# Gate products of an RG-LRU on quarters of the TensorE array

### What is the reference?

```python
xa = causal_depthwise_conv(xa, conv_w[l], conv_b[l])
...
xb = x.reshape(B, S, N_LRU_BLOCKS, LRU_BLOCK)          # 8 blocks of 64
r = jax.nn.sigmoid(jnp.einsum('bshi,hij->bshj', xb, w_a).reshape(B, S, C) + b_a)
i = jax.nn.sigmoid(jnp.einsum('bshi,hij->bshj', xb, w_x).reshape(B, S, C) + b_x)
log_a = -LRU_C * r.astype(jnp.float32) * jax.nn.softplus(-lam.astype(jnp.float32))
a = jnp.exp(log_a)
mult = jnp.sqrt(-jnp.expm1(2.0 * log_a))
u = mult * (i * x).astype(jnp.float32)
h = a * h_previous + u       # a scan along the sequence
```

### Which lines change?

Each head's gate is a product of its own, 64x64x512, still f32, on one quarter of the array. The recurrence gate (g = 0) uses the quarters on the diagonal; the input gate (g = 1) uses the other two, so that its two heads arrive with their halves of the partitions exchanged. ScalarE therefore reads the input gate's bank with two Tanh of 64 partitions, each from one half into the other. The waits for both banks stand ahead of the first product, semaphore values follow, and the weights and the input gate's bias are laid out on the host to fit.

```diff
 def gates(s):
     cj = s % 4
     pe.wait_ge(sem("v_conv"), 4 * s + 4)
     for g in range(2):
         if s >= 1:
-            pe.wait_ge(sem("a_ri"), 2 * (s - 1) + g + 1)
+            pe.wait_ge(sem("a_ri"), 3 * (s - 1) + 2 * g + 1)
...
-        pe.matmul(bank(g), lhsT=wbd[:, g * 4 + cj, :], rhs=XC[s % 2], start=True, stop=True).then_inc(sem("t_gate"), 1)
+
+    for g in range(2):
+        for a in range(2):
+            k0, m0 = 64 * a, 64 * (a ^ g)
+            ins = pe.matmul(bank(g, 0, 512, m0, m0 + 64), lhsT=wbd[k0:k0 + 64, g * 4 + cj, m0:m0 + 64], rhs=XC[s % 2][k0:k0 + 64, :],
+                            start=True, stop=True)
+        ins.then_inc(sem("t_gate"), 1)
...
 def lru_gates(s):
...
     act.wait_ge(sem("t_gate"), 2 * s + 2)
-    act.activation(out=II[s % 2], in_=bank(1), func=AF.Tanh, scale=0.5, bias=smc(SM_HB + 4 + cj)).then_inc(sem("a_ri"), 1)
+    for a in range(2):
+        p0, q0 = 64 * a, 64 * (1 - a)
+        act.activation(out=II[s % 2][p0:p0 + 64, :], in_=bank(1, 0, 512, q0, q0 + 64), func=AF.Tanh, scale=0.5,
+                       bias=sm[q0:q0 + 64, SM_HB + 4 + cj:SM_HB + 5 + cj]).then_inc(sem("a_ri"), 1)
...
-            wbd[0:64, g, cj, 0:64] = w[2 * cj]
-            wbd[64:128, g, cj, 64:128] = w[2 * cj + 1]
+            for a in range(2):
+                m0 = 64 * (a ^ g)
+                wbd[64 * a:64 * a + 64, g, cj, m0:m0 + 64] = w[2 * cj + a]
...
-    pp_shared[:, PP_BX:PP_BX + 4] = col(b_rg_x[0], 4)
+    pp_shared[:, PP_BX:PP_BX + 4] = np.roll(col(b_rg_x[0], 4), 64, axis=0)
```

More of the change, by code:

```diff
@@ L529, in lru_ss @@
                 if b == 0:
-                    pe.wait_ge(sem("a_ri"), 2 * (4 * tc + 5) + 1)
+                    pe.wait_ge(sem("a_ri"), 3 * (4 * tc + 5) + 1)
                 for cj in range(4):
@@ L575, in scores @@
                 elif i == 0:
-                    pe.wait_ge(sem("a_ri"), 2 * NS)
+                    pe.wait_ge(sem("a_ri"), 3 * NS)
                 else:
@@ L713, in lru_gates @@
                 act.wait_ge(sem("t_gate"), 2 * s + 2)
-                act.activation(out=II[s % 2], in_=bank(1), func=AF.Tanh, scale=0.5, bias=smc(SM_HB + 4 + cj)).then_inc(sem("a_ri"), 1)
+                for a in range(2):
+                    p0, q0 = 64 * a, 64 * (1 - a)
+                    act.activation(out=II[s % 2][p0:p0 + 64, :], in_=bank(1, 0, 512, q0, q0 + 64), func=AF.Tanh, scale=0.5,
+                                   bias=sm[q0:q0 + 64, SM_HB + 4 + cj:SM_HB + 5 + cj]).then_inc(sem("a_ri"), 1)
             def lru_decay(s):
                 cj = s % 4
-                act.wait_ge(sem("a_ri"), 2 * s + 1)
+                act.wait_ge(sem("a_ri"), 3 * s + 1)
                 if s >= 2:
@@ L983, in lru_input @@
                 dve.wait_ge(sem("v_a2"), s + 1)
-                dve.wait_ge(sem("a_ri"), 2 * s + 2)
+                dve.wait_ge(sem("a_ri"), 3 * s + 3)
                 dve.scalar_tensor_tensor(out=TT, in0=II[s % 2], scalar=1.0, in1=XC[s % 2], op0=ALU.add, op1=ALU.mult).then_inc(sem("v_u"), 1)
```

### Where does the old version spend its time?

The page is one execution under the profiler, slowest core; times in us unless marked ns, Lnnn a source line. Parts: engine busy times, 40 slices in busy tenths (PEclk is TensorE's granted clock), DMA queues, the critical chain, the costliest instruction groups (busy, mean ns, idle before and its releaser), DMA issues.

```text
span 571.2 us, 11490 instructions; the slowest of 8 cores (567.7 to 571.2 us)
## 1 busy us (share of the span) xinstructions
PE 446.1 (78%) x4180; PEld 238.7 (42%) x4180; DVE 349.1 (61%) x491; ACT 338.4 (59%) x494; POOL 97.2 (17%) x92
## 2 busy tenths in 40 slices
PE   0026989488578785999999986379999999479993
PEld 0025444243333332443444432257777777324441
DVE  1578375557466688876866656458777778233443
ACT  3203567756755855666766557757888888323331
POOL 0040000000000000000000000013252434306665
PEclk9999989778868978888888878558999999779997
DMA  8999850410100533280000006090000000307895
GB/s 239 339 290 202 158 148 0 114 35 2 63 10 2 139 60 97 75 221 0 2 0 2 1 17 251 27 134 18 3 4 3 4 3 3 112 1 261 290 300 216
DMA packets 15639, 54.93 MB, mean 96 GB/s; under 512 B 1632, under 2 KB 3808, under 8 KB 13920
## 3 DMA queue, kind: packets, MB, share of 16 engines
q1 hardware_dynamic: 12816, 45.81, 24.9%
q0 software_dynamic: 2768, 8.39, 9.0%
HBM read 52.10 MB, written 10.49 MB: 110 GB/s over the span
## 4 chain that ended last, share of the span: by engine, by line
PE 55%; ACT 17%; DVE 12%; issue 7%; DMA 5%; SPq 1%; POOL 1%; POOLq 0%; ACTq 0%; DVEq 0%
PE ps L505 12%; PE ps L611 9%; PE ps L646 9%; PE ps L486 6%; PE ps L583 6%; DMA big<-w_ada 5%; PE ps L500 4%; PE ps L524 3%; ACT L722 2%; DVE big L996 2%; ACT big L666 1%; ACT big L825 1%; ACT big L722 1%; ACT big L678 1%; ACT big L723 1%
## 5 line engine op out<-in xcount | busy, mean ns | idle before, releaser
L505 PE MATMUL ps<-big 128*128 128x512 bf16 x384 | 100.2, 418 | 2.7 <-DVE big L1028 2.7
L825 ACT ACTIVATE big<-ps 128x1024 bf16<-128x1024 f32 x76 | 75.5, 1017 | 14.4 <-PE ps L583 13.6
L486 PE MATMUL ps<-big 128*128 128x512 bf16 x256 | 69.1, 429 | 11.2 <-DVE big L1028 6.8
L1089 DVE TENSOR_TENSOR big<-big 128x1024 bf16<-128x1024 bf16 x76 | 66.7, 905 | 16.8 <-ACT big L825 15.7
L611 PE MATMUL ps<-big 128*64 128x32 bf16 (+2 forms) x1784 | 72.7, 244 | 4.2 <-DVE big L1089 2.1
L505 PEld LDWEIGHTS ps<-big 128*128 128x128 bf16 x384 | 40.0, 106 | 56.0 <-issue 30.4
L646 PE MATMUL ps<-big 128*128 128x512 bf16 x256 | 58.5, 390 | 6.1 <-DVE big L1110 4.5
L611 PEld LDWEIGHTS ps<-big 128*64 128x64 bf16 x1784 | 52.6, 124 | 16.1 <-issue 12.5
L583 PE MATMUL ps<-big 64*128 64x32 bf16 (+1 forms) x984 | 51.7, 252 | 8.4 <-ACT big L825 6.9
L462 PE MATMUL ps<-big 128*128 128x128 bf16 x128 | 13.9, 299 | 52.9 <-DVE big L892 39.9
L407 POOL COPY big<-big 128x3 f32<-128x3 f32 x16 | 3.0, 186 | 279.5 <-DVE big L974 279.5
(11 more groups left out here) (111 smaller groups left out, 623.9 us busy)
## 6 DMA issues: line engine op xcount, KB each, us to landing
big<-x SPq DMA_DIRECT2D x32, 512.0 KB, 5.9
big<-w_ada SPq DMA_DIRECT2D x8, 1024.0 KB, 20.0
out<-big SPq DMA_DIRECT2D x16, 512.0 KB, 3.4
big<-w_att POOLq DMA_DIRECT2D x4, 1024.0 KB, 13.1
big<-w_ada SPq DMA_DIRECT2D x8, 512.0 KB, 4.7
big<-vscr SPq DMA_DIRECT2D x2, 2048.0 KB, 9.1
big<-w_lru POOLq DMA_DIRECT2D x8, 256.0 KB, 29.4
vscr<-big SPq DMA_DIRECT2D x1, 2048.0 KB, 13.0
```

Of the source, the lines that this page charges most:

```text
L486: ins = pe.matmul(o, lhsT=WX[g][:, cj, kc, :], rhs=hT[:, kc, tc * 512:(tc + 1) * 512], start=(kc == 0), stop=(kc == 7))
L505: ins = pe.matmul(o, lhsT=hT[:, kc, i * 128:(i + 1) * 128], rhs=W_[:, kc, :], start=(kc == 0), stop=(kc == 7))
L825: act.activation(out=Pt[pt], in_=view(ps[:, sb_ * 512:sb_ * 512 + 1], [[512, 2], [1, 512]]), func=AF.Exp, scale=0.125).then_inc(sem("a_e"), 1)
L1089: dve.tensor_tensor(out=pv, in0=pv, in1=mview, op=ALU.mult).then_inc(sem("v_p"), 1)
```

### What were the times without the change?

| | |
|---|---|
| median of 3 executions | 573.35 us (572.7 to 573.46) |
| the profiled execution's own time | 572.98 us |
| its span in the profile, slowest core | 571.2 us |
| busy TensorE matmul / VectorE / ScalarE | 446.1 / 349.1 / 338.4 us (78 / 61 / 59% of the span) |
| chain that ended last: PE / ACT / DVE / issue / DMA | 55 / 17 / 12 / 7 / 5% |
| gate products (line 524) on that chain | 3% of the span |
| busy time of the records of line 524 | 36.7 us |
| mean granted TensorE clock of the core with the longest span | 0.868 of 2.4 GHz |

### Did it help?

Run time stayed within half a per cent, up by 0.42%.

The change made the kernel slower by a little: 575.76 us against 573.35 us, both medians of six executions, ratio 1.0042 (95% interval 1.0028 to 1.0056). The profiled execution took 575.74 us, its slowest core spans 574.2 us (571.2 us before). TensorE's matmuls are busy for 423.1 us instead of 446.1 us and ScalarE for 352.1 us instead of 338.4 us.

The account below looks back on a forecast made before the run. In the projection stage either TensorE or the ScalarE/VectorE chain was taken to set each slot's length. 573.35 + 4.3 (quarters) + 5.4 (second Tanh) = 583 us, 8 in 10 between 574 and 598 us.

Parts of the forecast that it names:

- the second Tanh: Input gate on ScalarE: one more Tanh per slot, 0.68 us, passed by the recurrence's chain in about eight slots, +5.4 us.
- the term for the quarters: Gate products on TensorE: eight records instead of four, overlap taken as given, +0.54 us in eight slots, +4.3 us.
- five record times at best: Gate products on TensorE: only one product's record overlaps the next product's first, so five record times instead of four, +0.54 us.
- Sixteen value products of 1.06 us: Attention's value products on column halves, all rows, seemed to run one after another, leaving unclear whether quarters run side by side.
- Some slots have nothing but TensorE on their chain: Projection stage: in slots such as those at 243.73 and 278.84 only TensorE is on the chain; four gate records cost 1.77 to 2.17 us.
- ScalarE waits anyway in those slots: Projection stage, TensorE-bound slots: ScalarE waits there anyway, so the extra Tanh was charged only in about eight other slots.
- The way to the other side: Gate products: quarters overlap fully, 0.9 us less in eight slots, half the second Tanh hides, 569 us; chance of faster 0.15.

### Why was the prediction wrong in its size?

Forecast was 583 us, 4.3 us lost to the quarters and 5.4 us to the second Tanh. Slower was right and the range (574 to 598 us) held the 575.76 us, but the loss was 2.4 us, not 10 us. The forecast failed in the term for the quarters: it charged 0.54 us more per slot, and the gate products became 0.75 us shorter, which then bought nothing.

**The main cause.** The change shortens TensorE's gate products by 0.75 us in each of 16 slots (1.77 to 1.02 us) and gains nothing by it, because TensorE then waits 0.6 to 0.9 us longer for VectorE to free a projection bank: 2.88 us in one slot where the kernel before, at a granted clock of 0.94, waits 1.99 us. In the changed kernel five of six such waits are followed by products at 1.2 GHz, in that kernel before one of six. The eight products behind them are on the chain and take 2.8 to 3.6 us instead of 1.9 us. Between the sixth and the sixteenth slot output (VectorE's last product of a slot) the change takes 155.4 us against 145.9 us. Issuing all gate products twice shortened the wait to 1.77 us and the kernel from 577.6 to 569.3 us. The second Tanh adds 0.96 us to ScalarE's part of a slot; with it alone the kernel took 572.4 us against 564.2 us for the kernel before on the same chip, and with the quarters and only one Tanh 567.8 us.

**Why the measured loss was only 2.4 us.** In the comparison the kernel before was granted 0.80 of TensorE's clock from 217 to 355 us on all cores, which cost it 8.4 us between its sixth and sixteenth slot output (154.3 us against 145.9 us at 0.94). It took 573.35 us then and 573.12 us on a second occasion, and 563.9 and 564.2 us on two other occasions, with a trace at 0.94 on one of them. The changed kernel took 575.8 and 577.6 us on two occasions, and for it the level hardly matters: its two cores at 0.80 took 154.9 us for this stretch, the six at 0.89 took 155.4 us. So a loss of 13.7 us (577.6 against 563.9 us, ratio 1.024) was met by a kernel before that had itself been slowed. Against that slowed kernel the changed one lost 4.5 us up to the sixth output and 1.1 us behind it, and gained 2.5 us from the last slot output to the end. Of the 4.5 us, 1.9 us lie between the first and the sixth output, where the second Tanh alone costs 1.2 to 1.4 us; 2.3 us lie ahead of the first output, where the kernel before differs by 2.5 us between its own two traces. What decides when the 0.80 level comes is open.

The steps of the prediction, one by one:

- *A second record of a quarter must wait for the first, and matmuls start in program order, so five record times at best: +0.54 us a slot.* This step failed: the gates cost 0.75 us less a slot. In one slot four records start at the same moment, 88.15 us, and the other four follow by 88.7 us. Two sets in a row took 1.88 us, one takes 1.02 us, so a set costs about 0.86 us (two record times of some 0.43 us) and some 0.15 us once. All four quarters run side by side. The Trainium skill, page "TensorE: Matmul & The Clock Gate", Part 3, says that matmuls in different tiles of the array run concurrently, which the trace agrees with; the strict order of starts that it also gives does not force the two records of one f32 product to stand next to each other. With the quarters and one Tanh the kernel did lose 3.6 us (567.8 against 564.2 us), close to the 4.3 us of the sum, but for another reason, the half clock behind the waits. That nearness is luck.
- *Sixteen value products of 1.06 us show that column halves run one after another.* Right as a row, but it said nothing about quarters that differ in rows and columns.
- *The second Tanh costs 0.68 us a slot in eight slots, 5.4 us.* Mis-sized: 0.83 to 0.96 us on ScalarE. From the first to the sixth slot output it cost 1.2 to 1.4 us alone and 1.5 to 1.9 us in the changed kernel, from the sixth to the sixteenth 3.5 us (149.4 against 145.9 us at about the same clock), of which 1.7 us are one more group of products at 1.2 GHz. The whole was 8 us between the medians on one occasion (572.4 against 564.2 us) and 6.4 us between the two traced executions.
- *Some slots have nothing but TensorE on their chain, so there only TensorE counts, at 1.77 to 2.17 us for the gates.* The readings were narrow: the eight pieces on that chain go from 1.77 to 2.97 us. And the slots were not bound by TensorE alone. At the same granted clock of 0.80 the changed kernel's gate products are shorter and its steps from one slot output to the next, from the sixth on, are the same to 0.1 us but for the first, 1.0 us longer, and the fifth, 0.4 us shorter; TensorE waits 0.4 to 1.2 us for a bank in the slots from 254 to 320 us, where it had waited 0.4 us at most. So the path through ScalarE and VectorE was as long as TensorE's own work. At 0.94 the kernel before waits 1.99 us for VectorE in such a slot, so nothing that TensorE saves could have been worth anything there.
- *ScalarE waits anyway in those slots.* Right: at 0.80 the second Tanh lengthened none of them.
- *The way to the other side (gates in half the time, 0.9 us less in eight slots, 569 us).* Its condition was met, gates in 58% of the time, and the time did not follow, for the wait behind it grew and ended at half clock.
- Left out: what the clock gives. The page of before had a granted clock of 8 of 10 over that stretch; I took the durations of those slots as fixed, and they were the ones that moved.

### What carries over to other kernels?

Before a product is made shorter, look at what its engine does next: if it then waits, the saving is nothing, and TensorE came back from such longer waits at 1.2 GHz more often (five of six instead of one of six), so that the work behind them got slower than before. An engine with no idle time in a slot need not be the only one that sets its length: ask how long the other engines' path through the slot is. A test costs one line: issue the shortened work twice; if the kernel gets faster, the idle time it left is what hurts. Read the granted clock of the kernel before by stretch as well, and repeat its time on another occasion, before a difference of a few tenths of a per cent is explained.

### What was not expected of the hardware?

- Two f32 products of 64x512 in each of two gates, on four quarters, ran in 1.02 us; two full 128x512 f32 products took 1.77 us. A record costs about as much in a quarter (0.43 us) as on the whole array (0.44 us).
- Two Tanh of 64 partitions between two operations of 128 partitions cost more than their own time: in the changed kernel four starts 0.71 us apart, before three starts 0.58 us apart.
- The same kernel took 573.35 us and 564.3 us, with a granted clock of 0.80 or 0.94 in its middle stretch. The variant with the second Tanh alone had 0.93 both times and took 570.8 and 572.4 us: slower than the kernel before at its best, faster than at its worst.
- The length of a wait alone does not tell the clock behind it. The kernel before and the one with the second Tanh alone have the same six waits to 0.01 us, and of the two groups below, each behind 2.26 us, one ran at full and one at half clock (before, then with the second Tanh, core 1 each):

```profile
298.20 1.89 PE L505 MATMUL ps<-big 128*128 128x512 bf16 x8 [2.26 <-DVE big L1028]
```

```profile
302.10 3.50 PE L505 MATMUL ps<-big 128*128 128x512 bf16 x8 [2.26 <-DVE big L1032]
```

- With the quarters and one Tanh, one wait of 3.25 us ended at full clock; in the changed kernel a wait of 3.25 us at the same place was followed by eight products in 3.57 us. Timeline of the first kernel, core 3:

```profile
332.49 1.89 PE L486 MATMUL ps<-big 128*128 128x512 bf16 x8 [3.25 <-DVE big L1034]
```

- The granted clock at the start of attention differed: 0.96 from 381 to 395 us in the changed kernel against 0.66 from 376 to 390 us before, on core 4 each, about the same distance behind the last slot. It is not tied to the change: the kernel before had 0.81 to 0.82 there on seven cores of its second trace, and its last stretch took 198.1 us instead of 199.8 us. That this is most of the 2.5 us that the last stretch gave back is argued, not shown.
- The level of 0.80 came on pairs of cores: cores 0 and 1 of the changed kernel, cores 4 and 5 of the quarters with one Tanh, and, by their times and mean clocks, cores 0 to 5 but not 6 and 7 in an execution of the kernel before.
- TensorE waited 0.8 to 2.3 us with no semaphore behind it on four cores while w_out was loaded (1.2 to 2.9 us on seven cores in the changed kernel's second trace), and up to 3.9 us when the load was moved, in its new place. Every such wait ended 1.2 to 1.6 us after a 16 KB packet of an instruction queue; that the instructions came late fits this and is not shown by a run of its own.
